# Weight casts in memory: forty transfers of an eighth in ten steps in place of five whole ones in five steps

**Profile.** The page is one execution under the profiler, slowest core; times in us unless marked ns, Lnnn a source line. Parts: engine busy times, 40 slices in busy tenths (PEclk is TensorE's granted clock), DMA queues, the critical chain, the costliest instruction groups (busy, mean ns, idle before and its releaser), DMA issues.

```text
span 1617.1 us, 29867 instructions; the slowest of 8 cores (1604.9 to 1617.1 us)
## 1 busy us (share of the span) xinstructions
PE 1478.5 (91%) x11492; PEld 1073.4 (66%) x11492; DVE 934.5 (58%) x1377; ACT 821.8 (51%) x1205; POOL 15.9 (1%) x25
## 2 busy tenths in 40 slices
PE   5759949999999999999879999999999999999996
PEld 0337617777777777777557677777787776777774
DVE  1227807888887888888724544445444355444454
ACT  1326506677776777666434444445444544444451
POOL 1100000000000000000000000000000000000000
PEclk8869969999999999999989999999999999999998
DMA  9993853776333332224952322133323133321311
GB/s 261 186 163 89 195 132 85 182 177 165 124 125 118 125 111 112 105 105 173 307 204 92 131 105 105 69 115 125 131 79 129 68 131 131 111 100 74 104 53 53
DMA packets 63292, 208.14 MB, mean 129 GB/s; under 512 B 9574, under 2 KB 11622, under 8 KB 57262
## 3 DMA queue, kind: packets, MB, share of 16 engines
q1 hardware_dynamic: 48304, 184.77, 31.9%
q0 software_dynamic: 14848, 21.47, 10.3%
HBM read 158.99 MB, written 79.18 MB: 147 GB/s over the span
## 4 chain that ended last, share of the span: by engine, by line
PE 71%; DVE 14%; DMA 7%; issue 4%; ACT 2%; another core or an unknown queue 1%; DVEq 0%; SPq 0%; POOL 0%; ACTq 0%; POOLq 0%
PE ps L654 28%; PE ps L522 16%; PE ps L515 12%; PE ps L647 8%; DMA W<-w_ada 4%; DMA W<-w_in 2%; DVE tmm L1240 2%; DVE hT L1116 2%; DVE wsT L1251 2%; DVE tmm L1259 1%; DVE vsn L1186 1%; DVE T L1231 1%; PE ps L544 1%; PE ps L771 1%
## 5 line engine op out<-in xcount | busy, mean ns | idle before, releaser
L522 PE MATMUL ps<-hT,W 128*128 128x256 bf16 x3072 | 353.1, 275 | 17.1 <-DMA W<-w_in 14.6
L522 PEld LDWEIGHTS ps<-hT,W 128*128 128x128 bf16 x3072 | 301.1, 99 | 62.5 <-issue 18.4
L654 PE MATMUL ps<-hT,W 128*128 128x256 bf16 x2048 | 231.4, 273 | 19.0 <-DVE wsT L1251 19.0
L515 PE MATMUL ps<-W,hT 128*128 128x512 bf16 x1024 | 236.8, 385 | 11.1 <-DMA W<-w_in 8.5
L654 PEld LDWEIGHTS ps<-hT,W 128*128 128x128 bf16 x2048 | 198.6, 98 | 48.9 <-issue 26.4
L1289 DVE SCALAR_TENSOR_TENSOR qk<-qk,ps 128x1024 f32<-128x1024 f32 x32 | 39.1, 1221 | 284.8 <-PE ps L654 284.8
L515 PEld LDWEIGHTS ps<-W,hT 128*128 128x128 bf16 x1024 | 98.9, 99 | 128.6 <-issue 25.7
L647 PE MATMUL ps<-W,vb 128*128 128x512 bf16 x512 | 117.2, 383 | 6.0 <-DVE T L1231 3.1
L647 PE MATMUL ps<-W,hT 128*128 128x512 bf16 x512 | 115.9, 379 | 3.1 <-DVE tmm L1259 3.1
L654 PE MATMUL ps<-Cf,W 128*128 128x256 bf16 x1024 | 117.0, 273 | 0.0
L836 ACT ACTIVATE vb<-ps 128x1024 bf16<-128x1024 f32 x32 | 32.7, 1023 | 164.6 <-PE ps L515 164.6
(11 more groups left out here) (161 smaller groups left out, 2218.4 us busy)
## 6 DMA issues: line engine op xcount, KB each, us to landing
xt<-x SPq DMA_DIRECT2D x32, 512.0 KB, 8.1
s_qk<-qk SPq DMA_DIRECT2D x16, 1024.0 KB, 3.9
xt<-s_qk SPq DMA_DIRECT2D x16, 1024.0 KB, 4.9
W<-s_wst SPq DMA_DIRECT2D x6, 2048.0 KB, 10.4
W<-w_ada SPq DMA_DIRECT2D x8, 1024.0 KB, 18.6
W<-w_in POOLq DMA_DIRECT2D x4, 2048.0 KB, 45.7
s_hts<-hT SPq DMA_DIRECT2D x16, 512.0 KB, 3.0
s_v<-vb SPq DMA_DIRECT2D x16, 512.0 KB, 2.7
```

The source lines that it names most:

```text
L515: ins = e.matmul(P[pr][:, H[n]], lhsT=h[:, kc, k * 128:(k + 1) * 128], rhs=W[:, kc, H[n]], start=(kc == 0), stop=(kc == 7))
L522: ins = e.matmul(P[pr][:, m * ST:(m + 1) * ST], lhsT=W[:, kc, c0 + m * 128:c0 + (m + 1) * 128], rhs=h[:, kc, :], start=(kc == 0), stop=(kc ...
L654: ins = e.matmul(P[pr][:, m * ST:(m + 1) * ST], lhsT=W[:, kc, c0 + m * 128:c0 + (m + 1) * 128], rhs=h[:, kc, :], start=(kc == 0), stop=(kc ...
```

**Old kernel.**

| | before |
|---|---|
| median of 3 runs (lowest to highest) | 1619.08 us (1618.9 to 1619.97) |
| the profiled execution, its own time | 1618.64 us |
| span of the slowest core in it (core 4) | 1617.1 us |
| spans of the cores, lowest to highest | 1604.9 to 1617.1 us |
| TensorE busy / VectorE / ScalarE / GpSimd | 1478.5 / 934.5 / 821.8 / 15.9 us |
| share of the chain that ended last: TensorE / VectorE / DMA | 71% / 14% / 7% |
| issue of the five casts by GpSimd (L468), us from the start | 151.0, 191.8, 275.6, 316.4, 357.3 |
| issue to landing of the three casts from w_in, median | 30.4 us |
| wait of TensorE for w_ada at L603, core 4 / core 2 / core 1 | 22.4 / 20.4 / 21.6 us |

**Reference program.**

```python
mod = jax.nn.silu(c) @ w_ada + b_ada
shift, scale, gate = jnp.split(mod, 3, axis=-1)
h = _rmsnorm(x, norm_g) * (1.0 + scale[:, None, :]) + shift[:, None, :]
p = h @ w_in
(q, k, v, z_gla, ra_f, ra_b, u, vs, z_gmlp, m_gla, m_gmlp) = _split_cols(p, IN_SPLITS)
...
y_gla = (o * jax.nn.silu(z_gla)) @ w_br_gla
...
y_gmlp = (u * sg * jax.nn.silu(z_gmlp)) @ w_br_gmlp
merged = jax.nn.sigmoid(m_gla) * y_gla + jax.nn.sigmoid(m_gmlp) * y_gmlp
return x + gate[:, None, :] * (merged @ w_out)
```

**Change tried.** The five casts are each cut into eight, by blocks of 128 rows of the weight. Four eighths are issued in each of steps 1 to 10, one matrix in two steps, and in a step they wait in turn for the first product of vs, the first of u, the first of the third gating input (zm) and the one of q. Before, a whole cast waited for the first product of u. The wait of SyncE in step 14 counts forty transfers.

```diff
-                    e.wait_ge(st_w, 80)
+                    e.wait_ge(st_w, 640)
...
-            for s in range(1, 6):
-                w, src = ((W_ML, w_in_v[:, :, C_MGLA:C_MGLA + 1024]),
-                          (W_MM, w_in_v[:, :, C_MGMLP:C_MGMLP + 1024]),
-                          (W_BM, w_brm.rearrange("(kc p) n -> p kc n", p=128)),
-                          (W_ZG, w_in_v[:, :, C_ZG:C_ZG + 1024]),
-                          (W_O, w_out.rearrange("(kc p) n -> p kc n", p=128)))[s - 1]
-                e.wait_ge(p_u, 2 * s + 1)
-                e.dma_start(out=wst[w].rearrange("p (a b) -> p a b", a=8), in_=src).then_inc(st_w, 16)
+            casts = ((W_ML, w_in_v[:, :, C_MGLA:C_MGLA + 1024]), (W_MM, w_in_v[:, :, C_MGMLP:C_MGMLP + 1024]),
+                     (W_BM, w_brm.rearrange("(kc p) n -> p kc n", p=128)), (W_ZG, w_in_v[:, :, C_ZG:C_ZG + 1024]),
+                     (W_O, w_out.rearrange("(kc p) n -> p kc n", p=128)))
+            for s in range(1, 11):
+                w, src = casts[(s - 1) // 2]
+                for i, (done, n) in enumerate(((p_vs, 2 * s + 1), (p_u, 2 * s + 1), (p_zm, 2 * s + 1), (p_q, s + 1))):
+                    kc = 4 * ((s - 1) % 2) + i
+                    e.wait_ge(done, n)
+                    e.dma_start(out=wst[w][:, kc * D:(kc + 1) * D], in_=src[:, kc, :]).then_inc(st_w, 16)
```

**Predicted.** The prediction took phase 1 to be bound by TensorE, except for the wait on w_ada blocks in step 2. It took 15 us for that wait and 1 us for the clock off 1619 us: 1603 us, range 1597 to 1611.

**Effect.** The edit saved 1.0% of the run time.

The changed kernel takes 1602.22 us (median; 1619.08 us before). The ratio to the kernel before is 0.9897, with a 95% interval of 0.9881 to 0.9912. A few disturbed executions occurred in all comparisons; the printed medians include them, the ratios and intervals leave them out.

What follows compares the result with a forecast made beforehand.

Steps and rivals of the forecast that it cites:

- The blocks would land about 15 us sooner: Gate in step 2: w_ada blocks land near 206 us, not 222, removing about 15 us on the critical path.
- The sum had 8.6 us for this: Step 2: x loads, one state store and three blocks, 2.75 MB, take about 8.6 us at 3.93 MB in 12.3 us.
- The first two eighths of step 2 would be nearly gone: Step 2: eighths issued near 182 and 191 us, about 2.3 us of all engines each, nearly gone by 200 us.
- The 3.8 us from the issue to the landing of a later block stay: Gate in step 2: the 3.8 us wait for a later w_ada block, which had the queues nearly to itself, stays.
- More steps with casts cost nothing: Ordinary steps of phase 1: TensorE is the bound, so more steps with a quarter of the traffic each cost nothing.
- The shorter idle time would save perhaps 1 us more: Matmuls around the gate's wait in step 2: shorter idle time leaves less work at the lower clock, perhaps 1 us.
- The total of 16 us: Whole kernel: 15 us of waiting and 1 us of lower-clock work taken off 1619 us, giving 1603 us.

**Why the prediction was right.**

The main cause: a whole cast of one weight matrix, issued 8.7 us ahead of the blocks of w_ada from which TensorE computes the gate in step 2, shared the DMA engines with them, and TensorE stood still for 21.2 us (mean of the cores) until the blocks landed. With that one cast moved behind the gate and nothing else changed, this waiting was 6.7 us and the kernel reached 0.9905 of the time before [0.9883, 0.9927], against 0.9897 [0.9881, 0.9912] for the full change; with all casts cut into eighths at their old places it stayed at 0.9990 [0.9979, 1.0001].

- *The blocks would land about 15 us sooner, since nearly all of the second cast's engine time is out of their way.* Right. The wait for w_ada fell from 21.2 to 6.5 us in the mean of the cores, by 14.7 us. On core 4 it took 24.5 us before from the issue of the x loads (197.5 us) to the first matmul that had waited (222.0 us), and 7.9 us after (192.7 to 200.6 us). The sum had 8.6 us for this, from the engine time of the plain transfers. It mixed two units there: two x loads, a state store and three blocks are 2.75 MiB, which is 2.88 MB, and give 9.0 us at the rate that it used; the forecast moves by less than 0.5 us. That the plain transfers cost about the same engine time with and without the cast is what made the sum hold (12.3 us beside the whole cast, 12.6 us with none).
- *The first two eighths of step 2 would be nearly gone when the blocks are loaded.* Right. Moved out of the way altogether, with every cast behind the gate, they left the wait at 6.8 us, not below the 6.5 us of the change.
- *The 3.8 us from the issue to the landing of a later block stay.* Right: 4.02 us on the same core. TensorE works during most of it and stands still for 0.68 us (0.60 before).
- *More steps with casts cost nothing.* Right. The 1379.0 us from the gate to the end became 1378.5 us in the mean of the cores, with TensorE busy 39.3 of every 40 us as before.
- *The shorter idle time would save perhaps 1 us more in the matmuls at the lower clock.* This step failed. The stretch from the gate's first matmul to the first product behind the gate holds, besides waiting for w_ada, 18.6 us before and 18.5 us after in the mean of the cores, so the gate's own work took as long with 6.5 us of waiting as with 21.2 us. On core 4 eight gate matmuls behind the wait took 5.82 us before and 5.69 us after, and in both the granted clock was 0.50, the lower level of 1.2 GHz, in their first microseconds. The first product behind the gate gained nothing either: it stayed at 3.61 us on four cores and at 5.30 us on two, and on the other two it went from 3.40 us to 5.08 and 4.93 us (15 of its 16 matmuls recorded). Why its clock differs between cores was not found out. The whole gain of the stretch, 14.8 us, is the wait's 14.7 us.
- *The total of 16 us.* It came to 16.9 us in the medians. The 1 us that the clock did not give was made up outside the gate: in the spans, the stretch accounts for 14.8 of 16.1 us in the mean of the cores, and the start of the gate came 0.8 us earlier and the rest was 0.5 us shorter. The starts differ by 6.4 us between the cores before and by 7.3 us after, and their mean was 192.0 us with no cast at all ahead of the gate, against 190.4 us in the changed kernel, so these two parts are put down to no cause.

The Trainium skill, "DMA: Bandwidth & Descriptors", section "Issuing engines are not separate DMA queues", says that transfers from SyncE and GpSimd run on the same 16 engines and interleave. The traces agree: on core 4 the gate's blocks, with the x loads and the store ahead of them, took three times as long to arrive beside the cast (24.5 against 7.9 us), while the engines' own time on the 3.9 MB of plain transfers around them hardly changed (12.3 against 11.6 us). The same page of the Trainium skill, section "Queues, rings and completion order", says that an engine takes turns between queues packet by packet. By that rule cutting a transfer that is issued at once gives its neighbours no earlier turn, and the run with the cut casts at their old places agrees, with 19.5 us of waiting against 21.2 us.

**What to carry to other kernels.**

Here a background transfer was free where nothing urgent shared the DMA engines, and cost 14.7 us where something did. So look up the stretch in which the main engine waits for a load, and see which other queue's packets fill the engines then. The cure here was to move that one transfer; cutting it, without moving it, changed almost nothing. A sum of the engine time that each queue takes in that stretch (share times length) estimates the wait without the other: here it gave 8.6 us, or 9.0 us with the units put right, where 7.9 us were measured.

**What the runs showed of the hardware that was not expected.**

The cast costs the DMA engines far more than its counted bytes suggest. In the kernel before, from 193 to 235 us on core 4, the cast's queue took 44.3% of 16 engines over 42 us for 1040 packets, which is 286 ns of an engine for a packet of 2 KB as counted; the plain queue took 29.4% for 1152 packets, 171 ns for one of 3.4 KB. So a megabyte counted in the cast's queue cost 8.9 us of all 16 engines, a plain one 3.1 us. The 2.1 MB counted are the bf16 bytes of one matrix; the float32 matrix that the cast reads has 4.2 MB, and by these it is still 4.4 us per MB. The traffic shows the cost too, in a stretch inside the wait of each kernel on core 4, first before, then after (the columns are busy time of TensorE, weight loads, VectorE, ScalarE and GpSimd, then granted clock, DMA share and GB/s):

```profile
201.00:221.50 20.50, 0.00 (x0) 0.00 (x0) 1.82 (x3) 0.00 (x0) 0.00 (x0) 0.54 0.98 203
```
```profile
195.00:200.50 5.50, 0.41 (x1) 0.00 (x0) 3.05 (x3) 0.00 (x0) 0.00 (x0) 0.77 1.03 370
```

The engines are full in both, but they move 203 GB/s with the cast among the transfers and 370 GB/s without it. The counted rate leaves out half of what the cast reads, so it does not tell whether the engines' time went into the conversion or into waiting for the memory; no run here takes that apart.
